# Two-layer decoder trunk on eight cores: four sets of tap matrices are built beside the first down projection and two beside the output projection, and the norms' chain runs in another order

## The chip, the cores and the metric

The kernel runs on all 8 cores of one Trainium2 chip, as one launch. The cores don't exchange anything: each computes 128 of the 1024 positions, with 32 more positions before them as a halo where a later step needs them (160 in all). The metric is the device time of the slowest core in microseconds (us); lower is better. Five engines work side by side on a core: TensorE (PE, matrix products), VectorE (DVE), ScalarE (ACT), GpSimd (POOL) and SyncE (SP, which only issues loads here). Each runs its own list of instructions in order and waits on semaphores for the others.

## What is computed

Layer 0 is a mixer (gated spatial part and sparse attention) with an output projection, then a SwiGLU feed-forward block. Layer 1 is a convolution module, then another such block. After each of the four sub-layers comes `x = LayerNorm(ALPHA * x + sublayer(x))`, and the convolution module has a fifth LayerNorm of its own:

```python
def conv_module(x, w_in, b_in, dw_w, dw_b, ln_g, ln_b, w_out, b_out):
    C = w_out.shape[0]
    h = x @ w_in + b_in
    h = h[..., :C] * jax.nn.sigmoid(h[..., C:])
    h = lax.conv_general_dilated(h, dw_w[:, None, :], window_strides=(1,),
                                 padding=[(CONV_WIDTH - 1, 0)],
                                 dimension_numbers=('NWC', 'WIO', 'NWC'),
                                 feature_group_count=C) + dw_b
    h = jax.nn.silu(layer_norm(h, ln_g, ln_b))
    return h @ w_out + b_out

def swiglu(x, w_gate, w_up, w_down):
    return (jax.nn.silu(x @ w_gate) * (x @ w_up)) @ w_down

def reference(...):
    for layer in range(DEPTH):
        ...                      # y = hybrid_mixer(x, ...) or conv_module(x, ...)
        x = layer_norm(ALPHA * x + y, norm_mix_g[layer], norm_mix_b[layer])
        f = swiglu(x, ffn_w_gate[layer], ffn_w_up[layer], ffn_w_down[layer])
        x = layer_norm(ALPHA * x + f, norm_ffn_g[layer], norm_ffn_b[layer])
    return x
```

D_MODEL is 1024, the hidden width 2816, the convolution has 31 taps per channel. Everything is float32.

## The kernel before

**Tiles.** Channels lie on the 128 partitions, positions along the free axis: an activation is 8 tiles of 128 channels x 160 positions (128 positions from the convolution's output on). The residual stream is `res`.

**Weights in two parts.** Each weight chunk (128 x 1024 float32, 512 KB) is loaded by SP into one of 9 raw buffers (`w_raw`, `late_raw`). ACT rounds it to the high part (`w_hi` or `late_hi`, L389), then DVE subtracts to get the low part in bfloat16 (`w_lo` or `late_lo`, L398). I call the second one a split. When it is done, SP may load the next chunk into that raw buffer; SP goes through the chunks in order. Each product is a pass over the high parts (L629) and one over the low parts (L636). How far the splits run ahead of the products is a table, `linear_ahead`; `upto(n)` in the programs of ACT and DVE means "do all splits up to chunk n here".

**An output of a projection with a norm behind it** (`w_out`, `down0`, `conv_out`, `down1`; 8 outputs each). When PE has finished output m, DVE adds it to `res` in two steps (L1483, then L1488, or L1485 in `conv_out`), prepares the next tile (L1494: ALPHA * res - shift), and adds a square to a running sum (L1430). ACT squares `res` (L1142). In DVE's `outputs`, the splits for later chunks stand ahead of the adds of each output.

**The norm's chain.** PE takes means over channels by multiplying with a constant matrix `mean_w`: `norm_share` for `res` (L780), `norm_squares` for the squares (L789 the running sum, L791 and L794 single squares). Squares 0 to 5 are in the running sum, 6 and 7 come singly. Behind it ACT copies the mean (L1147) and squares it (L1148), DVE centers tile 0 (L1440), forms the variance (L1456), centers tiles 1 to 3, ACT takes the root (L1150), DVE the reciprocal (L1460). Then each tile goes through DVE (L1445), ACT (L1161, L1162) and DVE (L1451), and PE starts the next products tile by tile. There are five norms, 0 to 4: behind `w_out`, `down0`, the convolution, `conv_out` and `down1`. `stay_busy` (L505) are matmuls whose results nobody reads.

**Tap matrices.** For tile c of the convolution PE applies the first `PE_TAPS[c]` taps as products with diagonal matrices (L827); DVE does the others. POOL builds the diagonals with affine selects (L1664, four taps each): 4 selects for tiles 0 to 4, 5 for tiles 5 and 6, 6 for tile 7. In POOL's program the sets of tiles 1, 2, 5 and 6 come as soon as attention is over, beside `w_out`; then `norm_casts(0)` (8 casts behind norm 0), the set of tile 0 once the second `gate0` product is done, the sets of 3 and 4 once the last `up0` product is done, beside `down0`; then `norm_casts(1)`; the set of 7 during the convolution. PE's `taps(c)` waits for a count, by the place of c in `DIAG_ORDER`.

## Time and profile before

| | us |
|---|---|
| median of 3 runs (584.74 to 599.45) | 586.47 |
| the profiled execution | 585.28 |
| its span on the slowest core (core 3) | 582.5 |
| spans of the 8 cores | 579.7 to 582.5 |

| engine, core 3 | busy us | share |
|---|---|---|
| PE | 523.5 | 90% |
| DVE | 446.2 | 77% |
| ACT | 370.6 | 64% |
| POOL | 59.8 | 10% |

| chain of work that ended last | share of the span |
|---|---|
| PE | 55% |
| DVE | 25% |
| issue (waiting for nothing the profile shows) | 9% |
| ACT | 7% |
| DMA | 3% |

Times below are us from the start of the span. The stages that matter: `w_out` ends and norm 0 runs from about 204 to 230, `gate0`/`up0` to 308, `down0` and norm 1 to 358, the convolution and norm 2 to 437, `conv_out` and norm 3 to 472, `gate1`/`up1` to 540, `down1` and norm 4 to the end. In a row of the timeline the first number is the start, the second the time from start to end; x8 is eight instructions merged; what stands in brackets is how long the engine had been idle and what ended it. Consecutive instructions of one engine overlap by some hundredths of a microsecond.

### The profile page before, as it was taken

What the parts mean: (1) busy time and instruction counts of PE and PEld (TensorE: products, weight loads), DVE (VectorE), ACT (ScalarE), POOL (GpSimd) and SP (SyncE); (2) the same over time, 40 slices, a digit from 0 to 9 for tenths busy, and PEclk for the clock granted to TensorE, in tenths of its full rate; (3) what the DMA queues carried; (4) which work ended last, traced back from release to release, by engine and by line L of the source; (5) the groups of instructions that cost most, each with busy time, mean ns of one, the idle gap of its engine ahead of it and who ended that gap; (6) DMA issues with size and microseconds to landing.
All of it is one profiled execution on the core that took longest, in us unless ns stands there. A gap on an engine that the chain in (4) does not pass through costs nothing.

```text
span 582.5 us, 11679 instructions; the slowest of 8 cores (579.7 to 582.5 us)
## 1 busy us (share of the span) xinstructions
PE 523.5 (90%) x4436; PEld 459.9 (79%) x4436; DVE 446.2 (77%) x902; ACT 370.6 (64%) x699; POOL 59.8 (10%) x120
## 2 busy tenths in 40 slices
PE   5999999969888997999998997899798699997994
PEld 3657897746566686999998997898788699997993
DVE  2654403586887588899996997799986889999695
ACT  3453414578667656798885857624437589898773
POOL 5100000231000170200005001002001010000000
PEclk8799999999998998999999998999899799999898
DMA  8880466788121086599998794352441639999961
GB/s 236 227 280 1 146 128 132 163 143 232 38 55 55 1 250 221 160 299 339 330 301 249 230 321 160 109 167 88 145 145 38 181 113 311 338 343 308 324 183 36
DMA packets 39843, 109.61 MB, mean 188 GB/s; under 512 B 3667, under 2 KB 14803, under 8 KB 39619
## 3 DMA queue, kind: packets, MB, share of 16 engines
q1 hardware_dynamic: 39040, 106.41, 60.1%
q0 software_dynamic: 640, 2.09, 1.4%
q8 instruction: 35, 0.57, 0.4%
q10 hardware_dynamic: 108, 0.38, 0.2%
q14 instruction: 20, 0.16, 0.1%
HBM read 108.26 MB, written 0.60 MB: 187 GB/s over the span
## 4 chain that ended last, share of the span: by engine, by line
PE 55%; DVE 25%; issue 9%; ACT 7%; DMA 3%; SPq 0%; POOL 0%; DVEq 0%; ACTq 0%
PE ps L629 19%; PE ps L636 9%; DVE w_lo L398 8%; PE ps L537 5%; PE ps L563 4%; PE ps L827 3%; PE ps L742 3%; ACT w_hi L389 3%; PE ps L545 2%; PE ps L728 2%; PE ps L569 2%; DMA w_raw<-in_x_t 2%; DMA w_raw<-in_weights 1%; DVE late_lo L398 1%; PE ps L587 1%
## 5 line engine op out<-in xcount | busy, mean ns | idle before, releaser
L398 DVE TENSOR_TENSOR w_lo<-w_raw,w_hi 128x1024 bf16<-128x1024 f32 x81 | 98.5, 1233 | 18.8 <-ACT w_hi L389 18.4
L389 ACT CAST w_hi<-w_raw 128x1024 fp32r<-128x1024 f32 (+1 forms) x85 | 86.4, 1035 | 13.4 <-DMA w_raw<-in_weights 8.6
L398 DVE TENSOR_TENSOR w_lo<-late_raw,w_hi 128x1024 bf16<-128x1024 f32 x75 | 90.9, 1222 | 4.8 <-ACT w_hi L389 4.6
L629 PE MATMUL ps<-act_r,w_hi 128*128 128x320 f32 (+1 forms) x480 | 86.7, 321 | 3.1 <-DVE q_f L1291 2.0
L389 ACT CAST w_hi<-late_raw 128x1024 fp32r<-128x1024 f32 x75 | 77.3, 1041 | 4.4 <-PE ps L636 4.4
L629 PEld LDWEIGHTS ps<-act_r,w_hi 128*128 128x128 f32 (+1 forms) x480 | 72.2, 190 | 4.2 <-DVE q_f L1291 2.4
L629 PE MATMUL ps<-act_r_m,w_hi 128*128 128x256 f32 x352 | 53.8, 294 | 2.0 <-DVE act_r_m L1451 2.0
L629 PE MATMUL ps<-h_r,w_hi 128*128 128x320 f32 (+1 forms) x304 | 48.1, 310 | 5.1 <-ACT w_hi L389 4.4
L629 PEld LDWEIGHTS ps<-h_r,w_hi 128*128 128x128 f32 x304 | 43.8, 199 | 6.4 <-ACT w_hi L389 5.4
L629 PEld LDWEIGHTS ps<-act_r_m,w_hi 128*128 128x128 f32 x352 | 46.6, 193 | 2.5 <-issue 2.3
L636 PE MATMUL ps<-act_b,w_lo 128*128 128x160 bf16 (+1 forms) x480 | 42.4, 234 | 2.7 <-DVE w_lo L398 2.7
L1664 POOL TENSOR_SCALAR_AFFINE_SELECT diag<-cols 128x512 f32<-128x512 f32 (+1 forms) x36 | 27.1, 791 | 163.8 <-PE ps L636 70.7
L636 PEld LDWEIGHTS ps<-act_b,w_lo 128*128 128x128 bf16 (+1 forms) x480 | 32.0, 98 | 8.4 <-DVE w_lo L398 3.2
L827 PE MATMUL ps<-conv_x,diag 128*128 128x128 f32 x274 | 34.9, 290 | 4.2 <-issue 4.2
L537 PE MATMUL ps<-x_r,w_hi 128*128 128x512 f32 (+1 forms) x128 | 33.7, 418 | 5.3 <-DVE x_r L395 3.1
L827 PEld LDWEIGHTS ps<-conv_x,diag 128*128 128x128 f32 x274 | 33.9, 205 | 4.6 <-issue 4.5
L537 PEld LDWEIGHTS ps<-x_r,w_hi 128*128 128x128 f32 x128 | 25.0, 205 | 15.1 <-DVE x_r L395 6.9
L742 PE MATMUL ps<-probs_t,v_sel_win 128*64 128x128 f32 x256 | 24.1, 295 | 5.8 <-ACT probs_t L1082 3.1
L505 PE MATMUL ps<-ident_b 128*128 128x128 bf16 x272 | 23.0, 247 | 5.6 <-DVE rstd L1456 2.7
L1142 ACT ACTIVATE square<-res 128x160 f32<-128x160 f32 (+1 forms) x32 | 10.3, 323 | 27.3 <-DVE res L1488 20.5
L636 PE MATMUL ps<-act_b_m,w_lo 128*128 128x128 bf16 x352 | 26.4, 221 | 0.0
L505 PEld LDWEIGHTS ps<-ident_b 128*128 128x128 bf16 x272 | 20.2, 113 | 7.7 <-DVE rstd L1456 3.7
(244 smaller groups left out, 1021.0 us busy)
## 6 DMA issues: line engine op xcount, KB each, us to landing
w_raw<-in_weights SPq DMA_DIRECT2D x94, 512.0 KB, 6.3
late_raw<-in_weights SPq DMA_DIRECT2D x88, 512.0 KB, 6.6
w_raw<-in_x_t SPq DMA_DIRECT2D x8, 512.0 KB, 5.9
nbias<-bias_scratch SPq DMA_DIRECT2D x6, 512.0 KB, 13.1
w<-in_w SPq DMA_DIRECT2D x1, 1024.0 KB, 10.1
nbias_late<-bias_scratch SPq DMA_DIRECT2D x2, 512.0 KB, 18.4
nbias<-bias_scratch SPq DMA_DIRECT2D x8, 112.0 KB, 9.3
res<-in_x_own POOLq DMA_DIRECT2D x1, 640.0 KB, 8.6
```

The source lines that it names most:

```text
L389: nc.scalar.copy(out, raw).then_inc(hi_done, 1)
L398: e.tensor_tensor(lo_part(c, 0, c.cols), raw, hi_part(c, 0, c.cols), ALU.subtract).then_inc(c.lo[0], 1)
L505: nc.tensor.matmul(ps[:, b, 0:P], ident_b[:], ident_b[:], start=True, stop=True)
L537: nc.tensor.matmul(ps[:, banks[h], 0:n], hi_part(c, k * P, (k + 1) * P), x_r[:, x, k, t0 + h * n:t0 + (h + 1) * n], start=(k == 0 and x == ...
L545: last = nc.tensor.matmul(ps[:, banks[h], 0:n], lo_part(c, k * P, (k + 1) * P), x_b[:, k, t0 + h * n:t0 + (h + 1) * n], start=False, stop= ...
L563: nc.tensor.matmul(out, x_r[:, x, k, t * P:(t + 1) * P], hi_part(c, *cut), start=(k == 0 and x == 0), stop=False)
L569: last = nc.tensor.matmul(out, x_b[:, k, t * P:(t + 1) * P], lo_part(c, *cut), start=False, stop=(k == KT - 1))
L629: nc.tensor.matmul(ps[0:m, b, 0:2 * t], hi_part(c, o_, o_ + m), x(k)[0], start=(k == 0), stop=False)
L636: last = nc.tensor.matmul(ps[0:m, b, 0:t], lo_part(c, o_, o_ + m), x(k)[1], start=False, stop=(k == tiles - 1))
L742: last = nc.tensor.matmul(ps[at % 2 * DH:(at % 2 + 1) * DH, b, 0:P], v, probs_t[0:w, gi % 3, j * P:(j + 1) * P], start=(at < 2), stop=(at ...
L827: last = nc.tensor.matmul(taps_sum(c), diag[c][:, j, :], conv_x[:, c, CONV_W - 1 - j:CONV_W - 1 - j + TM], start=(j == 0), stop=(j == PE_T ...
L1664: last = nc.gpsimd.affine_select(out=diag[c][:, at:at + n, :], in_=cols[:, t0:t0 + n].unsqueeze(2).broadcast_to([P, n, P]), compare_op=ALU ...
```

## The change

Four edits, in all five norms or in the order of work:

- **Squares.** The running sum takes one square fewer (0 to 4); PE adds squares 5, 6 and 7 singly, so one more pair of matmuls and one DVE add fewer per norm.
- **Order behind the sums.** ACT squares the mean first and copies it second; DVE forms the variance before it centers anything, then centers tiles 0 to 2, and the rest between the scalings.
- **Splits held back.** In DVE's `outputs` the splits are capped by `held`; one of those left waits behind the last add, the others come at the end of the norm.
- **Tap matrices.** The sets of 5 and 6 move on POOL from `w_out` to `down0`, behind those of 3 and 4.

```diff
@@ tensor_program, norm_squares
-            pe.wait_ge(ln_sqsum, (KT - 3) * (e + 1))
+            pe.wait_ge(ln_sqsum, (KT - 4) * (e + 1))
             nc.tensor.matmul(ps[:, 7, 0:t], mean_w[:], sq_sum[:, 0:t], start=True, stop=False)
-            pe.wait_ge(ln_sq, KT * e + KT - 1)
-            nc.tensor.matmul(ps[:, 7, 0:t], mean_w[:], square[:, KT - 2, 0:t], start=False, stop=False)
+            for k in (KT - 3, KT - 2):
+                pe.wait_ge(ln_sq, KT * e + k + 1)
+                nc.tensor.matmul(ps[:, 7, 0:t], mean_w[:], square[:, k, 0:t], start=False, stop=False)
             norm_share(e, KT - 1)
...
-    DIAG_ORDER = (1, 2, 5, 6, 0, 3, 4, 7)
+    DIAG_ORDER = (1, 2, 0, 3, 4, 5, 6, 7)
@@ scalar_program, norm
+            nc.scalar.activation(rstd[:, 0:t], ps[:, 6, 0:t], ACT.Square).then_inc(ln_mean, 1)
             nc.scalar.copy(mean[:, 0:t], ps[:, 6, 0:t]).then_inc(ln_mean, 1)
-            nc.scalar.activation(rstd[:, 0:t], ps[:, 6, 0:t], ACT.Square).then_inc(ln_mean, 1)
@@ vector_program, norm
-            centered(0)
-
-            dve.wait_ge(ln_mean, 2 * e + 2)
             dve.wait_ge(ln_sums, 2 * e + 2)
             nc.vector.tensor_tensor(rstd[:, 0:t], ps[:, 7, 0:t], rstd[:, 0:t], ALU.subtract).then_inc(ln_var, 1)
-            for k in range(1, 4):
+            dve.wait_ge(ln_mean, 2 * e + 2)
+            for k in range(3):
                 centered(k)
...
-                if k + 4 < KT:
-                    centered(k + 4)
+                if k + 3 < KT:
+                    centered(k + 3)
@@ vector_program, outputs
+            held = linear_ahead[STEP[name, KT - 3]] if name.endswith("_out") else linear_ahead[STEP[name, KT - 1]] - (name == "down0")
             for m in range(KT):
-                upto(linear_ahead[STEP[name, m]], dve)
+                upto(min(linear_ahead[STEP[name, m]], held), dve)
...
-                if m >= 3:
+                if 3 <= m < KT - 1:
                     square_sum(e, m - 2)
+            upto(min(linear_ahead[STEP[name, KT - 1]], held + 1), dve)
             norm(e)
@@ vector_program, the convolution
-                    if c >= 3:
+                    if 3 <= c < KT - 1:
                         square_sum(2, c - 2)
@@ pool_program
-        for c in (1, 2, 5, 6):
+        for c in (1, 2):
             diagonals(c)
         norm_casts(0)
         pool.wait_ge(lin_full, STEP["gate0", 1] + 1)
         diagonals(0)
         pool.wait_ge(lin_full, STEP["up0", FT - 1] + 1)
-        diagonals(3)
-        diagonals(4)
+        for c in (3, 4, 5, 6):
+            diagonals(c)
         norm_casts(1)
```

**POOL, from the end of attention to the convolution.** The names are the sets in the order of their memory: `diag_122` to `diag_125` are those of tiles 1, 2, 5, 6, and `diag_126` to `diag_128` those of 0, 3, 4. Before:

```order
L1664 AFFINE_SELECT diag_123<-cols 128x512 x3
L1664 AFFINE_SELECT diag_123<-cols 128x384
L1664 AFFINE_SELECT diag_124<-cols 128x512 x4
L1664 AFFINE_SELECT diag_124<-cols 128x384
L1664 AFFINE_SELECT diag_125<-cols 128x512 x4
L1664 AFFINE_SELECT diag_125<-cols 128x384
L1595 CAST act_b<-res 128x160 x8
L1664 AFFINE_SELECT diag_126<-cols 128x512 x3
```

Now, from the last set beside `down0` on:

```order
L1665 AFFINE_SELECT diag_128<-cols 128x512 x3
L1665 AFFINE_SELECT diag_128<-cols 128x384
L1665 AFFINE_SELECT diag_124<-cols 128x512 x4
L1665 AFFINE_SELECT diag_124<-cols 128x384
L1665 AFFINE_SELECT diag_125<-cols 128x512 x4
L1665 AFFINE_SELECT diag_125<-cols 128x384
L1596 CAST act_b<-res 128x160 x8
```

Ten selects (`diag_124`, `diag_125`) have left the stretch ahead of the first eight casts and stand ahead of the next eight.

**DVE, the last two outputs of `w_out` and norm 0.** Before:

```order
L1430 TENSOR_TENSOR sq_sum<-sq_sum,square 128x160
L398 TENSOR_TENSOR w_lo<-late_raw,w_hi 128x1024
L1483 TENSOR_TENSOR res<-res,ps 128x160
L1488 TENSOR_TENSOR res<-res,ps 128x160
L1494 SCALAR_TENSOR_TENSOR res<-res,shift 128x160
L1430 TENSOR_TENSOR sq_sum<-sq_sum,square 128x160
L1483 TENSOR_TENSOR res<-res,ps 128x160
L1488 TENSOR_TENSOR res<-res,ps 128x160
L1430 TENSOR_TENSOR sq_sum<-sq_sum,square 128x160
L1440 TENSOR_TENSOR res<-res,mean 128x160
L1456 TENSOR_TENSOR rstd<-ps,rstd 128x160
L1440 TENSOR_TENSOR res<-res,mean 128x160 x3
```

Now:

```order
L1431 TENSOR_TENSOR sq_sum<-sq_sum,square 128x160
L1483 TENSOR_TENSOR res<-res,ps 128x160
L1488 TENSOR_TENSOR res<-res,ps 128x160
L1494 SCALAR_TENSOR_TENSOR res<-res,shift 128x160
L1431 TENSOR_TENSOR sq_sum<-sq_sum,square 128x160
L1483 TENSOR_TENSOR res<-res,ps 128x160
L1488 TENSOR_TENSOR res<-res,ps 128x160
L398 TENSOR_TENSOR w_lo<-late_raw,w_hi 128x1024
L1454 TENSOR_TENSOR rstd<-ps,rstd 128x160
L1441 TENSOR_TENSOR res<-res,mean 128x160 x3
```

The split has moved from ahead of output 6 to behind output 7, the last add of squares is gone, and the variance stands ahead of all centering. In `down0` the second of two splits ahead of output 7 moves in the same way.

**DVE, the last outputs of `conv_out` and norm 3.** Before, from the adds of output 5 on:

```order
L1485 SCALAR_TENSOR_TENSOR res<-ps,cols,res 128x128
L1494 SCALAR_TENSOR_TENSOR res<-res,shift 128x128
L1430 TENSOR_TENSOR sq_sum<-sq_sum,square 128x128
L398 TENSOR_TENSOR w_lo<-late_raw,w_hi 128x1024
L1483 TENSOR_TENSOR res<-res,ps 128x128
L1485 SCALAR_TENSOR_TENSOR res<-ps,cols,res 128x128
L1494 SCALAR_TENSOR_TENSOR res<-res,shift 128x128
L1430 TENSOR_TENSOR sq_sum<-sq_sum,square 128x128
L398 TENSOR_TENSOR w_lo<-late_raw,w_hi 128x1024
L1483 TENSOR_TENSOR res<-res,ps 128x128
L1485 SCALAR_TENSOR_TENSOR res<-ps,cols,res 128x128
L1430 TENSOR_TENSOR sq_sum<-sq_sum,square 128x128
```

Now, from the adds of output 6 on, and the end of the norm:

```order
L1483 TENSOR_TENSOR res<-res,ps 128x128
L1485 SCALAR_TENSOR_TENSOR res<-ps,cols,res 128x128
L1494 SCALAR_TENSOR_TENSOR res<-res,shift 128x128
L1431 TENSOR_TENSOR sq_sum<-sq_sum,square 128x128
L1483 TENSOR_TENSOR res<-res,ps 128x128
L1485 SCALAR_TENSOR_TENSOR res<-ps,cols,res 128x128
L398 TENSOR_TENSOR w_lo<-late_raw,w_hi 128x1024
L1454 TENSOR_TENSOR rstd<-ps,rstd 128x128
...
L398 TENSOR_TENSOR w_lo<-late_raw,w_hi 128x1024 x2
L398 TENSOR_TENSOR w_lo<-w_raw,w_hi 128x1024 x2
```

Two splits have left the outputs; one stands behind the last add, the other at the norm's end, where four now come in a row instead of three.

## Rows read from the trace of the kernel before

**Rows 1.** Timeline of POOL: start, length, instruction

```profile
201.26 13.44 POOL L1664 TENSOR_SCALAR_AFFINE_SELECT diag<-cols 128x512 f32<-128x512 f32 x18 [58.69 <-PE ps L742]
...
308.80 7.39 POOL L1664 TENSOR_SCALAR_AFFINE_SELECT diag<-cols 128x512 f32<-128x512 f32 x8 [67.06 <-PE ps L636]
```

**Rows 2.** Groups of DVE by shape, 204 to 215.9: count | busy us, mean ns

```profile
L398 DVE TENSOR_TENSOR w_lo<-w_raw,w_hi 128x1024 bf16<-128x1024 f32 x3 | 4.8, 1585 | 0.0
L1494 DVE SCALAR_TENSOR_TENSOR res<-res,shift 128x160 f32<-128x160 f32 x3 | 2.1, 714 | 0.0
```

**Rows 3.** The same groups, 216 to 224.2

```profile
L398 DVE TENSOR_TENSOR w_lo<-late_raw,w_hi 128x1024 bf16<-128x1024 f32 x3 | 3.7, 1220 | 0.0
...
L1430 DVE TENSOR_TENSOR sq_sum<-sq_sum,square 128x160 f32<-128x160 f32 x4 | 1.3, 320 | 0.0
L1494 DVE SCALAR_TENSOR_TENSOR res<-res,shift 128x160 f32<-128x160 f32 x4 | 1.3, 318 | 0.0
```

**Rows 4.** Timeline of w_out: outputs 1, 3, 5, 6, 7 on DVE, then norm 0

```profile
210.28 0.31 DVE L1483 TENSOR_TENSOR res<-res,ps 128x160 f32<-128x160 f32 x1
...
215.70 0.31 DVE L1483 TENSOR_TENSOR res<-res,ps 128x160 f32<-128x160 f32 x1
...
220.08 0.31 DVE L1483 TENSOR_TENSOR res<-res,ps 128x160 f32<-128x160 f32 x1
220.17 0.73 PE L636 MATMUL ps<-cat_b,w_lo 128*128 128x160 bf16 x8
...
223.34 0.32 DVE L1483 TENSOR_TENSOR res<-res,ps 128x160 f32<-128x160 f32 x1
223.69 0.32 DVE L1488 TENSOR_TENSOR res<-res,ps 128x160 f32<-128x160 f32 x1
...
225.28 0.59 PE L794 MATMUL ps<-square,mean_w 128*128 128x160 f32 x2
...
226.04 0.32 DVE L1456 TENSOR_TENSOR rstd<-ps,rstd 128x160 f32<-128x160 f32 x1
```

**Rows 5.** Timeline of PE in w_out: high parts of outputs 2 and 3

```profile
206.42 1.44 PE L629 MATMUL ps<-cat_r,w_hi 128*128 128x320 f32 x8
...
208.47 1.44 PE L629 MATMUL ps<-cat_r,w_hi 128*128 128x320 f32 x8
```

**Rows 6.** Timeline, end of down0 and norm 1

```profile
351.33 0.32 DVE L1488 TENSOR_TENSOR res<-res,ps 128x160 f32<-128x160 f32 x1
...
352.93 0.43 PE L794 MATMUL ps<-square,mean_w 128*128 128x160 f32 x2
...
353.69 0.32 DVE L1456 TENSOR_TENSOR rstd<-ps,rstd 128x160 f32<-128x160 f32 x1
```

**Rows 7.** Timeline, end of conv_out, norm 3 and the start of gate1/up1

```profile
457.15 0.81 PE L636 MATMUL ps<-act_b_m,w_lo 128*128 128x128 bf16 x8
...
459.94 0.35 DVE L1485 SCALAR_TENSOR_TENSOR res<-ps,cols,res 128x128 f32<-128x128 f32 x1
...
462.51 0.28 DVE L1456 TENSOR_TENSOR rstd<-ps,rstd 128x128 f32<-128x128 f32 x1
...
472.85 2.35 DVE L398 TENSOR_TENSOR w_lo<-w_raw,w_hi 128x1024 bf16<-128x1024 f32 x2
...
475.12 0.41 DVE L1565 TENSOR_TENSOR sum_f<-ps,half 128x256 f32<-128x256 f32 x1
```

**Rows 8.** Windows: length, PE, PEld, DVE, ACT, POOL busy; PEclk, DMA share, GB/s

```profile
318.00:320.00 2.00, 2.00 (x33) 2.00 (x31) 0.64 (x2) 0.00 (x0) 0.00 (x0) 1.00 0.86 256
...
359.00:360.00 1.00, 1.00 (x5) 1.00 (x5) 0.87 (x3) 1.00 (x4) 0.50 (x2) 0.50 0.00 0
...
510.00:520.00 10.00, 10.00 (x110) 9.59 (x107) 10.00 (x15) 9.40 (x18) 0.00 (x0) 1.00 1.01 342
```

**Rows 9.** The chain in order of time: first products behind norms 0 and 1

```profile
230.35 7.28 PE ps L629 x48
...
358.00 8.81 PE ps L629 x48
```

More of the change, by code:

```diff
@@ L1428, in square_sum @@
             if k > 1:
-                dve.wait_ge(ln_sqsum, (KT - 3) * e + k - 1)
+                dve.wait_ge(ln_sqsum, (KT - 4) * e + k - 1)
             nc.vector.tensor_tensor(sq_sum[:, 0:t], square[:, 0, 0:t] if k == 1 else sq_sum[:, 0:t], square[:, k, 0:t],
```

## The prediction

> **What bounds the kernel now.** I read the page first, then the chain, then the timeline around each norm, then windows of busy time. The chain that ended last runs for 55% on PE and 25% on DVE (the second table above), so no single engine bounds the whole; each stage has to be asked. In `gate0`/`up0` and in `down0` from output 2 on, PE runs without a gap, and nothing of the change lies on its path. What the change touches are the stretches where PE waits for DVE. The first is `w_out`: PE needs 2.05 us per output when nothing holds it (208.47 - 206.42, [rows 5]), but DVE's adds of outputs 1 to 3 come 2.71 us apart ((215.70 - 210.28)/2) and those of 3 to 5 come 2.19 us apart [rows 4]. At the end PE has finished all products at 220.90, and DVE adds the last output only until 224.01 [rows 4]. So DVE is the bound of `w_out`, and the norm hangs on its last add. The others are the norms' chains, `conv_out`, and the start of `gate1`/`up1`.
>
> **POOL beside `w_out`.** DVE's interval falls from 2.71 to 2.19 when POOL's 18 selects end at 214.70 [rows 1], although an add of squares (0.24) joins it there. The same operations show it: with POOL at work a split takes 1585 ns and L1494 714 ns [rows 2]; without it 1220 and 318 ns [rows 3]. So each DVE instruction with two inputs in SBUF pays 0.37 to 0.40 us beside a select, 0.76 per output. With 8 selects of 13.44/18 = 0.75 us, POOL ends at 201.26 + 6.0 = 207.2, just ahead of the first such instruction at 207.6.
> The Trainium skill states, in "SBUF — State Buffer", section "Who interferes with whom", that VectorE with two SBUF inputs contends with a GpSimd instruction that reads SBUF, and that the loser blocks for the whole instruction. The rows agree on who is slowed, but not on the size: 0.4 us against a select's 0.75. With a whole select for each of the six splits and L1494 that are freed, the saving would be 6 x 0.75 = 4.5 us instead of 2.3, and the total 2.2 us larger. The rows decide.
>
> **Term 1, outputs 1 to 7 of `w_out`.** Output 1's add now comes after two undisturbed instructions: 210.28 - 1.07 = 209.21 (0.4 for each of split and L1494, 0.27 for the norm's first subtraction and the shorter queue). Outputs 2 and 3 follow 2.19 - 0.24 = 1.95 apart (no add of squares yet), 4 and 5 at 2.19. The split ahead of output 6 is gone, so 6 and 7 follow 1.06 apart, which is what 7 shows today, having no split ahead of it. The last add starts at 209.21 + 2 x 1.95 + 2 x 2.19 + 2 x 1.06 = 219.61 instead of 223.34: **-3.73**. PE follows: from 208.47 with 2.05 per output it starts the products of output 7 at 216.67 and ends at 218.7, ahead of the add. If PE bound it from somewhere in between, it would be at most 0.9 later; if the selects' slowing had another cause, only the split's 1.14 remains. Range of the term: -1.1 to -3.7.
>
> **Term 2, from the last add to the variance.** Today 224.01 to 226.04, 2.03 us [rows 4]: the last add of squares (0.24) delays PE's four pairs of matmuls (0.27 us from start to start), and the variance (L1456) waits behind tile 0's centering. Now the running sum and squares 5 and 6 are ready early, so only two pairs stand behind the last add. ACT's square (0.37 with its wait) and PE's last pair (0.59, L794) make about 1.0 us. Beside them DVE does the moved split, 1.14 from the last add: the variance starts 1.06 after the add, **-0.97**. The split's cover is gone if PE is faster, so this is also the floor. Behind the variance the root, two ACT casts and the reciprocal keep their spacing. Norm 0 together: **-4.7**.
>
> **Norm 1.** PE ends `down0` itself, so the adds don't move. Its pairs can start 0.5 us sooner, minus the extra pair of 0.27 that now fills a wait: L794 moves from 352.93 to about 352.4 and the variance from 353.69 to about 353.0 [rows 6]. The moved split starts at 351.6 and ends at 352.8, just in time. **-0.7** (0 to -0.8).
>
> **Norm 2.** The 32 idle matmuls ahead of the sums end when the last square is ready, so PE is the bound: the extra pair (0.22) takes what the missing add gives, and only the variance's earlier place remains. **-0.25** (0 to -0.4).
>
> **Norm 3.** Two splits of 1.135 us each leave the outputs (x2 from 472.85 to 475.12, [rows 7]). But PE ends the product of output 7 only at 457.96, so the last add ends at 458.65 instead of 460.29: -1.65, not -2.3. From there to the variance it is 1.35 instead of 2.22 (462.51 - 460.29), as in term 2 with slower pairs: the variance comes 2.5 sooner. Then one split more stands at the norm's end, and the first sum of `gate1`/`up1` (L1565 at 475.12) is queued behind it on DVE, as it is today. From there DVE is busy without a gap (10.00 of 10, [rows 8]), so the 1.135 is paid in full. **-1.35** (-0.4 if PE's pairs run at half clock).
>
> **Norm 4.** As norm 1, with nothing behind it that could take it back: **-0.75** (0 to -0.8).
>
> **Ten selects beside `down0`.** POOL's first eight there run from 308.80 to 316.19 in both kernels [rows 1]; the next ten take 0.75 us each at the rate beside `w_out` and 0.92 at the rate of those eight (7.39/8), so until 323.7 to 325.4. Between 318 and 320 DVE is busy for 0.64 us of 2 and PE for all of it [rows 8]; two splits started at 322.1 can then be slowed by 0.4 each, with about 0.8 us before PE reaches their chunks. I take **0**; if the cover is gone it costs up to 0.8 once, and if PE waited for each of the ten, 10 x 0.4 = 4. The set of tile 5 is needed by PE only at 409, and the casts behind the selects at 357.
>
> **Held splits and loads.** A raw buffer freed later means a load issued later: in `conv_out` one load moves from 459.7 to about 470.4. Loads run at a share of 1.01 and 342 GB/s in the next stage [rows 8], so it starts with one chunk (1.53 us at that rate) less in hand, partly made up by the earlier start. ACT shows no wait for a load there today: **0**, at most 1.5.
>
> **Sum.** -4.7 - 0.7 - 0.25 - 1.35 - 0.75 = -7.75 us. On the profiled execution that is 585.28 - 7.75 = 577.5; that execution lies 1.2 below the median of 586.47, which gives 578.7. I forecast **578.3**.
>
> **The rivals.**
> - *The clock eats part of it.* Behind norm 1 the first 48 products take 8.81 us, behind norm 0 7.28 [rows 9], and PE's granted clock in the first of these stands at 0.50, its lower level of 1.2 GHz [rows 8], after a stretch in which PE had worked about half the time. Behind norm 0 today the same fall comes while PE runs idle matmuls, where it costs nothing. Norm 0 now comes sooner, and the fall can land on its 48 products: +1.5; on norm 3's pairs, another +0.9. Time 579.8 to 580.8. For it: every norm still leaves PE half idle. Against: the idle stretch ahead of norm 0's sums shrinks from 3.1 to 1.5 us. The Trainium skill, "TensorE: Matmul & The Clock Gate", section "What's actually happening", says the array falls to 1.2 GHz when it has been idle; by that rule either direction is open, since norm 1's fall can vanish too (-1.5, 576.8).
> - *The selects' part doesn't come.* PE or ACT, not DVE, takes over in `w_out`, and term 1 is -1.5 to -2.8: 579.3 to 580.6. Against: PE's 2.05 and ACT's one cast and one square (1.4) are below 2.19.
> - *The selects hurt `down0`.* Ten selects at 0.4 on the path: 582.3. It needs PE to wait on every one of the slowed splits; the rows give DVE room.
> - *Slower than before.* The loads become the bound of `gate1`/`up1` and `down1`. About 59 chunks follow; to lose 7.75 us each must take 0.13 us longer than the 1.53 at 342 GB/s, so from below 315 GB/s on it decides: at 300 GB/s (1.75) 59 x 0.22 = 13 us, 591. For it: the share is 1.01. Against: bytes and order of the loads are unchanged, and one chunk's deficit is paid once.
> - *Nothing moves*, because another core is bound elsewhere: spans differ by only 2.8 us, so a gain of 5 or more shows.
>
> **Chances.** Forecast with its spread (577 to 579.5) 0.50; clock or a smaller term 1 (579.5 to 581) 0.27; better than forecast, by norm 1's clock or a larger contention gain (575 to 577) 0.12; selects hurt, 581 to 584, 0.07; no change or slower 0.04. The range 575.5 to 581.5 leaves out about 1 to 2 in 10. Two per cent, about what a measurement can tell from no change, is 11.7 us, so faster means below 574.7 (from 586.47), which needs more than every term at its best end and norm 1's clock on top: 0.05. Slower takes the loads: 0.02. Within two per cent: 0.93.
>
> **What would show it.** Right: DVE's adds of outputs 2 to 5 of `w_out` evenly 1.95 to 2.2 apart, the variance of norm 0 near 221.3, splits there at 1.22; POOL's long row beside `down0` as 18 selects until 322 to 325, with PE gapless there; the first sum of `gate1`/`up1` about 7 us sooner. Wrong: a wait of PE for DVE inside `down0`, a wait of ACT for a load behind 480, or a granted clock of 0.5 under the first 48 products behind norm 0.

## The result and the profile after

| | before | changed |
|---|---|---|
| median, us | 586.47 (584.74 to 599.45; a fourth run took 615.08) | 578.1 (4 runs, 577.29 to 580.43) |
| ratio, 95% interval | | 0.987 [0.9847, 0.9892] |
| the profiled execution, us | 585.28 | 577.29 |
| its spans on the 8 cores | 579.7 to 582.5 | 571.1 to 575.5 |

The changed kernel is 1.3% faster, 7.6 us of 586.47. The forecast was 578.3 with a range of 575.5 to 581.5. The change lies within two per cent, but not within the noise: the interval is a quarter of a per cent wide on either side.

The page of the slowest core, which is now core 7 (busy times, then shares of the chain that ended last):

```profile
PE 519.9 (90%) x4446; PEld 457.1 (79%) x4446; DVE 445.7 (77%) x897; ACT 370.9 (64%) x699; POOL 59.6 (10%) x120
...
PE 57%; DVE 24%; issue 8%; ACT 7%; DMA 3%; SPq 0%; POOL 0%; ACTq 0%; DVEq 0%
```

As before no engine bounds the whole. POOL's timeline on core 7, against [rows 1]: attention ends 1.55 later on this core than on core 3 of before, so all its times are to be read from 202.81, not from 201.26. Lines L1480 to L1494 have the same numbers in both kernels; the variance is L1454 here, PE's last pair L795, POOL's selects L1665.

```profile
202.81 5.50 POOL L1665 TENSOR_SCALAR_AFFINE_SELECT diag<-cols 128x512 f32<-128x512 f32 x8 [59.80 <-PE ps L742]
...
307.42 15.42 POOL L1665 TENSOR_SCALAR_AFFINE_SELECT diag<-cols 128x512 f32<-128x512 f32 x18 [67.06 <-PE ps L636]
```

DVE's groups in `w_out` from 207.5 to 217.5, against [rows 2]: a split takes 1218 ns instead of 1585, and L1494 320 instead of 714.

```profile
L398 DVE TENSOR_TENSOR w_lo<-w_raw,w_hi 128x1024 bf16<-128x1024 f32 x2 | 2.4, 1218 | 0.0
L1494 DVE SCALAR_TENSOR_TENSOR res<-res,shift 128x160 f32<-128x160 f32 x5 | 1.6, 320 | 0.0
```

The timeline of `w_out` and norm 0 on core 7, against [rows 4]: outputs 1, 2, 3, 4, 6 and 7 on DVE, the held split, PE's mean pair of tile 7 and its last pair of squares, ACT's square of the mean, the variance.

```profile
210.76 0.32 DVE L1483 TENSOR_TENSOR res<-res,ps 128x160 f32<-128x160 f32 x1
...
212.72 0.31 DVE L1483 TENSOR_TENSOR res<-res,ps 128x160 f32<-128x160 f32 x1
...
214.68 0.32 DVE L1483 TENSOR_TENSOR res<-res,ps 128x160 f32<-128x160 f32 x1
...
216.87 0.32 DVE L1483 TENSOR_TENSOR res<-res,ps 128x160 f32<-128x160 f32 x1
...
220.13 0.31 DVE L1483 TENSOR_TENSOR res<-res,ps 128x160 f32<-128x160 f32 x1
...
221.18 0.31 DVE L1483 TENSOR_TENSOR res<-res,ps 128x160 f32<-128x160 f32 x1
...
221.77 1.22 DVE L398 TENSOR_TENSOR w_lo<-late_raw,w_hi 128x1024 bf16<-128x1024 f32 x1
...
222.30 0.43 PE L780 MATMUL ps<-res,mean_w 128*128 128x160 f32 x2
...
222.57 0.43 PE L795 MATMUL ps<-square,mean_w 128*128 128x160 f32 x2
222.77 0.30 ACT L1148 ACTIVATE rstd<-ps 128x160 f32<-128x160 f32 x1 [0.55 <-PE ps L780]
...
223.12 0.33 DVE L1454 TENSOR_TENSOR rstd<-ps,rstd 128x160 f32<-128x160 f32 x1
```

The intervals from output 1 to 4 are 1.96, 1.96 and 2.19, and the one from 6 to 7, without a split, is 1.05: the forecast's 1.95, 2.19 and 1.06. Norm 1 on core 7, against [rows 6]: last add, held split, PE's last pair, variance (now 1.66 behind the add, 2.36 before).

```profile
350.07 0.32 DVE L1488 TENSOR_TENSOR res<-res,ps 128x160 f32<-128x160 f32 x1
350.31 1.22 DVE L398 TENSOR_TENSOR w_lo<-w_raw,w_hi 128x1024 bf16<-128x1024 f32 x1
...
351.19 0.43 PE L795 MATMUL ps<-square,mean_w 128*128 128x160 f32 x2
...
351.73 0.33 DVE L1454 TENSOR_TENSOR rstd<-ps,rstd 128x160 f32<-128x160 f32 x1 [0.20 <-ACT rstd L1148]
```

`conv_out`, norm 3 and the start of `gate1`/`up1` on core 7, against [rows 7]: PE's high parts of output 7, the last add, its split, the variance, four splits (two merged rows; three before, two of them in the row shown), the first sum.

```profile
451.03 1.19 PE L629 MATMUL ps<-act_r_m,w_hi 128*128 128x256 f32 x8
...
453.96 0.35 DVE L1485 SCALAR_TENSOR_TENSOR res<-ps,cols,res 128x128 f32<-128x128 f32 x1
454.23 1.21 DVE L398 TENSOR_TENSOR w_lo<-late_raw,w_hi 128x1024 bf16<-128x1024 f32 x1
455.36 0.28 DVE L1454 TENSOR_TENSOR rstd<-ps,rstd 128x128 f32<-128x128 f32 x1
...
464.59 2.35 DVE L398 TENSOR_TENSOR w_lo<-late_raw,w_hi 128x1024 bf16<-128x1024 f32 x2
466.87 2.35 DVE L398 TENSOR_TENSOR w_lo<-w_raw,w_hi 128x1024 bf16<-128x1024 f32 x2
469.13 0.41 DVE L1566 TENSOR_TENSOR sum_f<-ps,half 128x256 f32<-128x256 f32 x1
```

Windows of core 7, columns as in [rows 8]: the first products behind norm 0, and `gate1`/`up1`.

```profile
228.00:230.00 2.00, 2.00 (x9) 2.00 (x8) 1.76 (x7) 2.00 (x6) 0.65 (x3) 0.50 0.73 297
...
508.00:518.00 10.00, 10.00 (x110) 9.37 (x109) 10.00 (x16) 8.87 (x18) 0.00 (x0) 1.00 1.01 340
```

The granted clock is 0.50 under the products behind norm 0 of this core, and the way to norm 1's products is 1.53 us longer than on the other seven. Behind norm 1, where cores 1, 3 and 5 lost about as much before ([rows 9] show core 3), no core loses it now.

**A ruler for all runs.** A stage's end depends on when attention ended on that core (199 to 205 us), so the stages are measured from mark to mark, each mark a start in the timeline: **A** POOL's first select behind attention to the add (L1483) of output 7 of `w_out`; **B** from there to norm 0's variance; **C** the first product behind norm 0 to that behind norm 1; **D** to that behind norm 2; **E** to the add of output 7 of `conv_out`; **F** to norm 3's variance; **G** to the first sum of `gate1`/`up1`; **H** to norm 4's variance. Between B and C lie 4.30 to 4.32 us in every run but `b_write` (4.18) and `c_idle` (4.36 and 4.41 on two cores). One number means that the cores lie close to it, nearly always within 0.04 and never over 0.1; "all" is from the first mark to the last, mean over the cores. In some executions a pair of cores or more has a granted clock of 0.81 for a long stretch (in the profile of `a_pool` cores 2 and 3, from 235 to 396) and takes some per cent longer; ratios leave such executions out where others are on record (before: 599.45 and 615.08), and the rows of `a_pool` and `b_write` are those of the six other cores.

| run | A | B | C | D | E | F | G | H | all |
|---|---|---|---|---|---|---|---|---|---|
| before | 22.08 | 2.70-3.05 | 127.65 | 78.37-79.93 | 21.70 | 2.46-3.18 | 12.61 | 99.08-100.17 | 372.44 |
| changed | 18.37 (one 18.55) | 1.94 | 127.08 (one 128.61) | 78.08-78.19 | 19.46-20.09 | 1.73 | 13.75 | 98.35-99.49 | 364.49 |
| a_pool | 19.50 | 2.77-3.63 | 127.77 | 78.36-79.92 | 21.70 | 3.17 | 12.61 | 99.04-99.15 | 371.14 |
| a_held | 20.94 | 2.71 | 127.67 (one 129.22) | 78.36 | 19.43-20.45 | 2.45-2.85 | 13.74 | 99.07-99.41 | 369.73 |
| a_chain | 22.08 | 1.93 | 126.98 | 78.11-78.40 | 21.69 | 1.66 | 12.62 | 98.34-99.40 | 368.40 |
| d_sq | 22.08 | 2.16 (one 3.22) | 127.20 (one 128.72) | 78.30 | 21.70 | 1.75-2.07 | 12.61 | 98.54-99.04 | 369.47 |
| b_write | 19.50 | 2.71-3.63 | 127.77 | 78.36-79.71 | 21.70 | 2.46-3.18 | 12.60 | 99.04-100.07 | 370.01 |
| c_poolidle | 19.51 (one 19.62) | 2.71 | 127.77 (one 129.31) | 78.38-78.46 | 21.72 | 2.46-3.17 | 12.61 | 99.06-100.03 | 369.32 |
| c_late | 18.37 | 1.94 | 127.21 (one 128.75) | 78.12 (one 79.71) | 19.43-20.45 | 1.71-2.63 | 13.75 | 98.37-99.49 | 364.67 |
| c_held4 | 17.47 | 2.01 | 127.22 (two 128.60) | 78.13 (one 79.69) | 19.43-20.45 | 1.71-2.62 | 13.75 | 98.37-99.51 | 363.81 |
| c_idle | 18.37 | 1.93 | 127.08 | 78.10-79.78 | 19.44 | 1.72 | 13.75 | 98.37-99.46 | 364.05 |
| d_after | 18.37 | 1.93 | 127.08 (one 127.20) | 78.08-79.72 | 20.01-20.44 | 1.72-2.68 | 13.75 | 98.55-99.51 | 365.10 |
| d_combo | 17.48 | 2.01 | 127.22 | 78.12-78.47 | 19.42 | 1.71 | 13.74 | 98.36 | 362.58 |
| d_best | 17.48 | 2.01 | 127.22 | 78.10 | 19.43 | 1.72 | 13.74 | 98.37-100.31 | 362.93 |

Where a stage from B on has a range, the granted clock was at 0.50 for some microseconds on the cores with the longer values, or lay there at another place. The longer values of A (18.55, 19.62) and those of 4.36 and 4.41 have no such stretch under them, and their cause is open.

### The profile page after: what moved, and what is told of

It reads as the page before. It is cut to its first block, busy times and chain, and to the rows that moved or that the text cites. A ratio compares the mean times of both kernels' runs of the same rounds, so it can differ in the third digit from the quotient of the medians.

```text
span 575.5 us, 11689 instructions; the slowest of 8 cores (571.1 to 575.5 us)
## 1 busy us (share of the span) xinstructions
PE 519.9 (90%) x4446; PEld 457.1 (79%) x4446; DVE 445.7 (77%) x897; ACT 370.9 (64%) x699; POOL 59.6 (10%) x120
## 4 chain that ended last, share of the span: by engine, by line
PE 57%; DVE 24%; issue 8%; ACT 7%; DMA 3%; SPq 0%; POOL 0%; ACTq 0%; DVEq 0%
PE ps L629 19%; PE ps L636 9%; DVE w_lo L398 8%; PE ps L537 5%; PE ps L563 4%; PE ps L742 3%; PE ps L828 3%; ACT w_hi L389 3%; PE ps L728 2%; PE ps L545 2%; PE ps L569 2%; DMA w_raw<-in_x_t 2%; DVE late_lo L398 1%; PE ps L780 1%; DMA w_raw<-in_weights 1%
## 5 line engine op out<-in xcount | busy, mean ns | idle before, releaser
L629 PEld LDWEIGHTS ps<-h_r,w_hi 128*128 128x128 f32 x304 | 42.5, 193 | 7.3 <-ACT w_hi L389 5.9
L1665 POOL TENSOR_SCALAR_AFFINE_SELECT diag<-cols 128x512 f32<-128x512 f32 (+1 forms) x36 | 27.2, 794 | 164.9 <-PE ps L636 72.3
L537 PEld LDWEIGHTS ps<-x_r,w_hi 128*128 128x128 f32 x128 | 26.2, 213 | 14.0 <-DVE x_r L395 5.4
L505 PE MATMUL ps<-ident_b 128*128 128x128 bf16 x272 | 20.8, 230 | 8.5 <-ACT x_r L389 2.3
L505 PEld LDWEIGHTS ps<-ident_b 128*128 128x128 bf16 x272 | 17.9, 103 | 10.6 <-DVE rstd L1454 3.0
L728 PE MATMUL ps<-ident,probs 128*128 128x128 f32 (+1 forms) x138 | 24.2, 294 | 1.9 <-DVE probs L1343 1.7
```

What stands on the lines that cost most here:

```text
L505: nc.tensor.matmul(ps[:, b, 0:P], ident_b[:], ident_b[:], start=True, stop=True)
L537: nc.tensor.matmul(ps[:, banks[h], 0:n], hi_part(c, k * P, (k + 1) * P), x_r[:, x, k, t0 + h * n:t0 + (h + 1) * n], start=(k == 0 and x == ...
L629: nc.tensor.matmul(ps[0:m, b, 0:2 * t], hi_part(c, o_, o_ + m), x(k)[0], start=(k == 0), stop=False)
L728: last = nc.tensor.transpose(ps[0:w, b, j * P:(j + 1) * P], probs[:, u % 2, c0:c0 + w], ident[:])
L1665: last = nc.gpsimd.affine_select(out=diag[c][:, at:at + n, :], in_=cols[:, t0:t0 + n].unsqueeze(2).broadcast_to([P, n, P]), compare_op=ALU ...
```

## The experiments

**One part alone, and writes in place of selects.**

`a_pool` is the move of the tap matrices alone:

```diff
-    DIAG_ORDER = (1, 2, 5, 6, 0, 3, 4, 7)
+    DIAG_ORDER = (1, 2, 0, 3, 4, 5, 6, 7)
@@ pool_program
-        for c in (1, 2, 5, 6):
+        for c in (1, 2):
...
-        diagonals(3)
-        diagonals(4)
+        for c in (3, 4, 5, 6):
+            diagonals(c)
```

> The kernel before with the move of the tap matrices alone (sets 5 and 6 built beside the first down projection). My theory: it acts only through DVE's instructions in the output projection. The splits there take 1.22 us instead of 1.585 throughout, the add of output 1 starts 1.07 sooner and outputs 1 to 3 come 1.95 apart instead of 2.71: the time from the first select to the last add falls by 2.6 us, nothing moves at the four later norms (0 beside the down projection), and the kernel gets 2.6 us faster. Rival 1, selects hurt the down projection: the 48 products behind norm 1 come 0.8 to 4 us later counted from those behind norm 0. Rival 2, DVE is not the bound of the output projection once the selects are gone: less than 1.5 us.

All runs of `a_pool` had such cores, so its ratio of 1.0199 [1.0126, 1.0272] says nothing on the edit; the stages do. A fell by 2.58, as forecast, and C rose by 0.12. But B rose to 3.63 on five of the six cores. Core 4, timeline of PE:

```profile
220.84 0.54 PE L780 MATMUL ps<-res,mean_w 128*128 128x160 f32 x2 [1.42 <-DVE res L1488]
222.22 0.87 PE L789 MATMUL ps<-sq_sum,mean_w 128*128 128x160 f32 x2 [0.85 <-DVE sq_sum L1430]
222.89 0.74 PE L791 MATMUL ps<-square,mean_w 128*128 128x160 f32 x2
```

The windows of the same core, columns as in [rows 8]:

```profile
220.00:222.00 2.00, 0.54 (x2) 0.30 (x2) 1.93 (x8) 0.46 (x2) 0.00 (x0) 1.00 1.06 363
222.00:224.00 2.00, 1.78 (x7) 1.81 (x8) 0.08 (x1) 0.21 (x1) 0.00 (x0) 0.53 0.96 340
```

PE stood idle for 1.42 and 0.85 us, the clock fell, and the four pairs, all on the path, took 0.53 each from start to start instead of 0.27. The clock gives back 0.9 of the 2.6. Over all stages the part brings only 1.3, since more cores than before also have longer values in D and F.

`a_held` is the held splits alone (the three lines with `held` of the diff).

> The kernel before with the held splits alone. My theory: the last add of the output projection comes 1.14 us sooner (one split less), the last add of conv_out 1.65 us sooner, of which the split that now stands behind norm 3 takes 1.14 back, so the first sum of gate1/up1 gains 0.5; norms 1 and 4 don't move, since PE ends the down projections. Sum -1.65 us. Rival: the held split behind the last add delays the variance here, where the old chain stands (centering tile 0 first), so that norm 0 gains less than 1.14 and norms 1 and 4 lose up to 0.6 each: about 0 in all. A rival for conv_out: PE can give only 0.5 to 1.0 there, and the whole of norm 3 is then a loss.

Ratio 0.9923 [0.9893, 0.9953]. A fell by 1.14, B stayed at 2.71, G rose by 1.13, and norms 1 and 4 (C, H) didn't move, as forecast. E fell by 2.26 on three cores, not by 1.65; on the other five by 1.25 to 1.75. So the forecast floor from PE's product of output 7 isn't one of work. The rival (a split delays the old chain) is out: B doesn't move, because ACT's copy of the mean (L1147) is later than the split's end. Core 0, timeline of DVE:

```profile
222.28 1.22 DVE L398 TENSOR_TENSOR w_lo<-late_raw,w_hi 128x1024 bf16<-128x1024 f32 x1
223.93 0.33 DVE L1440 TENSOR_TENSOR res<-res,mean 128x160 f32<-128x160 f32 x1 [0.42 <-ACT mean L1147]
224.17 0.32 DVE L1456 TENSOR_TENSOR rstd<-ps,rstd 128x160 f32<-128x160 f32 x1
```

`a_chain` is the change of squares and order alone, and `d_sq` the squares without the order.

> The kernel before with the change of the squares and of the order behind the sums, without held splits and without the tap matrices' move. My theory: last add to variance in norm 0 from 2.03 to 1.1 us (-0.9), norm 1 -0.7, norm 2 -0.25, norm 3 -0.85, norm 4 -0.75, sum -3.5 us. Rival: without the held split nothing fills DVE there and the gain of norm 0 is larger, but the extra pair of matmuls in norm 2 and norm 3 takes it back (norm 2 0, norm 3 -0.4): sum -2.8. If the three parts add up, this one, the move alone and the held splits alone give -7.75 together by the terms on record; the whole change measured 1.3% or 7.6 us.

> The kernel before with the change of the squares alone (the running sum takes squares 0 to 4, PE adds 5, 6 and 7 singly), without the change of the order. By the terms on record the two together bring last add to variance in norm 0 from 2.70 to 1.94 us (start to start). My theory: the squares bring most of it, since PE's pairs wait 0.85 us for the last add of squares: 2.70 to 2.2, and norm 1's products come 0.5 sooner behind norm 0's (127.15 instead of 127.65). Rival: the variance still waits behind tile 0's centering and ACT's copy, so the squares alone give 0.2 or less, and the order is what counts.

`a_chain`: ratio 0.9906 [0.9871, 0.9941] (`d_sq` has two runs, of 581.8 and 624.55, and no ratio). B 1.93 (-0.77), C -0.67, D -0.26, F 1.66 (-0.80 against the shortest of before), H -0.74 (shortest to shortest): -3.2, and more on cores that had lost clock before. `d_sq`: B 2.16, so the squares bring 0.54 of it and the order 0.23; C -0.45 by the squares and -0.22 by the order. Without a held split B is 1.93, with one 1.94: the split costs nothing there. What the variance waits for in `a_chain` is ACT's square of the mean, and that waits for PE's mean pair of tile 7, which is queued behind the pairs of squares. In norm 3 the held split does set the variance, by a little: F is 1.72 with it and 1.66 without.

The three parts bring -1.30, -2.71 and -4.04 over all stages, together -8.05; the whole change -7.95. These means hold the clock's jumps, which fall differently in each run, so the near agreement is partly chance. Stage by stage, with the shortest value of each, the parts add up as well: A -3.72 against -3.71 in the whole change, B -0.77 against -0.76, C -0.53 against -0.57, E -2.27 against -2.24, H -0.79 against -0.73.

`b_write` is `a_pool` with six constant writes of POOL over the memory of sets 5 and 6, beside `w_out`:

```diff
         for c in (1, 2):
             diagonals(c)
+        for c in (5, 6):
+            for _ in range(3):
+                pool_wait(nc.gpsimd.memset(diag[c][:], 0.0))
```

> The kernel with the move of the tap matrices alone, but where the selects of tiles 5 and 6 stood beside the output projection POOL writes six times a constant over the same memory (an instruction that reads nothing from SBUF), about as long in all. Theory A, the slowed DVE instruction competes with POOL's reads: splits there at 1.22 us and L1494 at 0.32, and the time of the move alone (-2.6 us). Theory B, any work of POOL slows DVE: splits at about 1.6 as long as POOL writes, and the time of before. What the kernel computes is unchanged.

Core 4, timeline of POOL:

```profile
206.83 13.08 POOL L1677 MEMSET diag<- 128x2432 f32 x6
```

DVE's groups beside it, 208 to 219.5:

```profile
L398 DVE TENSOR_TENSOR w_lo<-late_raw,w_hi 128x1024 bf16<-128x1024 f32 x3 | 3.7, 1217 | 0.0
...
L1494 DVE SCALAR_TENSOR_TENSOR res<-res,shift 128x160 f32<-128x160 f32 x6 | 1.9, 318 | 0.0
```

POOL was busy until 219.9, and nothing on DVE was slower; A is 19.50, as in `a_pool`. Theory A holds: POOL at work doesn't slow DVE while it only writes, and its selects, which also read SBUF, do. What else a select does differently from a constant write isn't separated by this run. The ratio is 0.9946 [0.9911, 0.998]. The Trainium skill, "SBUF — State Buffer", section "Who interferes with whom", states that a DVE instruction with two SBUF inputs contends with a GpSimd instruction that reads SBUF, not with one that only writes it; `a_pool`, the kernel before and this run show both halves. That the loser blocks for a whole instruction, which the prediction carried over from there, the rows don't bear out: a split takes 0.37 us more beside selects of 0.75 beside `w_out`, and at most 0.43 more (1.65) beside `down0`.

**The changed kernel with one edit.**

`c_idle` has more idle matmuls, 12 for 8 at each step of a norm's chain, and 20 for 8 twice in `conv_out`:

```diff
-                    stay_busy(7, BUSY)
+                    stay_busy(7, BUSY + 4)
...
                     if m == first == AT_ONCE:
-                        stay_busy(7, BUSY)
+                        stay_busy(7, BUSY + (12 if k in (2, 3) else 0))
```

> The changed kernel with more idle matmuls where PE waits: 12 instead of 8 at each of the four steps of a norm's chain, and 20 instead of 8 beside the shares of tiles 2 and 3 in conv_out, where the trace of the changed kernel shows PE idle for 1.2 us twice and the granted clock at 0.50 under the products of output 7 on seven of eight cores. Theory, the clock falls because PE stands idle there: no core has the fall, the products of output 7 take 1.19 us instead of 2.06 everywhere, the stretch from conv_out's first product to the variance of norm 3 falls from 21.75 to 21.17, no core's 48 products behind norm 0 take 8.81; in all -0.6 us on most cores and about -1.5 on the slowest. Rival: the clock falls whatever PE does there (a budget of the chip), and the time stays; or the added matmuls delay real ones: +0.2 to +0.8 per norm.

The timeline of PE in the changed kernel, core 0, ahead of the high parts of output 7:

```profile
446.65 0.79 PE L780 MATMUL ps<-res,mean_w 128*128 128x128 f32 x2 [1.18 <-DVE res L1485]
447.24 1.06 PE L505 MATMUL ps<-ident_b 128*128 128x128 bf16 x8
448.06 2.06 PE L629 MATMUL ps<-act_r_m,w_hi 128*128 128x256 f32 x8
```

Its window:

```profile
448.00:450.00 2.00, 2.00 (x12) 1.91 (x11) 1.93 (x9) 1.25 (x3) 0.00 (x0) 0.50 0.79 182
```

The same place in `c_idle`, core 0:

```profile
447.24 1.28 PE L505 MATMUL ps<-ident_b 128*128 128x128 bf16 x20
449.03 0.49 PE L780 MATMUL ps<-res,mean_w 128*128 128x128 f32 x2 [0.52 <-DVE res L1485]
449.36 0.61 PE L505 MATMUL ps<-ident_b 128*128 128x128 bf16 x8
449.78 1.20 PE L629 MATMUL ps<-act_r_m,w_hi 128*128 128x256 f32 x8
```

And its window, at a granted clock of 1.00:

```profile
448.00:450.00 2.00, 1.48 (x22) 1.30 (x20) 1.96 (x6) 1.12 (x3) 0.00 (x0) 1.00 0.77 225
```

E is 19.44 on all eight cores, and no core loses clock behind norm 0. Two cores lost it elsewhere, in the convolution (D 79.8, where PE had stood idle for 3.4 and 2.3 us), so the mean over all stages fell by only 0.44. Ratio 0.9823 [0.9804, 0.9842]. The rival that the clock falls whatever PE does is out at the places that were filled; that a fall comes at another place instead isn't.

`c_poolidle` is `a_pool` with idle matmuls in the wait ahead of the pairs:

```diff
+            if e == 0:
+                stay_busy(7, 2 * BUSY)
             norm_share(e, KT - 2)
+            if e == 0:
+                stay_busy(7, BUSY)
             norm_squares(e)
```

> The move of the tap matrices alone, with 16 idle matmuls ahead of the mean's matmul of tile 6 in the output projection and 8 behind it, where PE stood idle for 1.42 and 0.85 us. Theory: in the move alone the granted clock fell to 0.50 under the four pairs behind the last add, and last add to variance took 3.63 us instead of 2.71, which gave back 0.92 of the 2.57 gained; with the idle time filled it is 2.71 again, and the products behind norm 0 start 22.2 + 4.3 us after the first select on every core. Rival: the 3.63 has another cause than the clock (it stays 3.63 at a granted clock of 1.0), or the idle matmuls delay the pairs.

Core 4, the same pairs as above, at a granted clock of 1.00:

```profile
221.62 0.51 PE L789 MATMUL ps<-sq_sum,mean_w 128*128 128x160 f32 x2 [0.40 <-DVE sq_sum L1434]
221.96 0.43 PE L791 MATMUL ps<-square,mean_w 128*128 128x160 f32 x2
```

B is 2.71 on every core. The cause of the 3.63 was the clock, and with PE's idle time filled the clock didn't fall there. One core lost it behind the chain instead (C 129.31). Ratio 0.9948 [0.9932, 0.9964]. The Trainium skill, "TensorE: Matmul & The Clock Gate", section "What's actually happening", puts it so that activity releases the throttle; this run and `c_idle` agree.

`c_late` starts the selects one output later: `STEP["down0", 0]` in place of `STEP["up0", FT - 1]` in POOL's wait.

> The changed kernel, where the selects beside the first down projection start one output later, when PE has finished its output 0. Theory: the selects cost 0.10 us in the changed kernel (127.08 against 126.98 us between the products behind norm 0 and norm 1), because POOL starts just as DVE prepares the first products of the down projection; started later they fall into DVE's free time: -0.1 us, norm 1's products 126.98 behind norm 0's. Rival: they slow the splits wherever they lie, and the last of them reach norm 1's chain or the casts behind it: +0.1 to +1.

The theory was wrong: C is 127.21, not 126.98 (ratio 0.9886 [0.983, 0.9941]). Output 0 is added 87.62 us behind the first product behind norm 0 instead of 88.65 (PE's wait of 0.66 for L1561 is gone), but now the selects lie beside the splits of outputs 1 to 4. Core 0, DVE's adds of outputs 1, 2 and 3 in `c_late`, 5.86 and 5.85 apart:

```profile
317.56 0.31 DVE L1483 TENSOR_TENSOR res<-res,ps 128x160 f32<-128x160 f32 x1
...
320.27 3.22 DVE L398 TENSOR_TENSOR w_lo<-late_raw,w_hi 128x1024 bf16<-128x1024 f32 x2
323.42 0.30 DVE L1483 TENSOR_TENSOR res<-res,ps 128x160 f32<-128x160 f32 x1
...
329.27 0.31 DVE L1483 TENSOR_TENSOR res<-res,ps 128x160 f32<-128x160 f32 x1
```

In the changed kernel the same core has 4.22 between them (320.28, 324.50, 328.73). The selects are nearly free in the changed kernel because they end before output 1 is added, not because DVE has room anywhere in `down0`.

`c_held4` holds one more split back in `w_out`: `KT - 4` for `KT - 3` in `held`, for this projection.

> The changed kernel with one more split held back in the output projection (the cap stands at output 4 instead of 5), so that one stands behind norm 0's chain instead. Theory: DVE still sets the last add by some tenths; it comes 0.6 to 0.9 us sooner (first select to last add 17.5 to 17.8 instead of 18.37, the floor being PE's end of output 7), and behind norm 0 DVE has room for the split, so the whole gains 0.6 to 0.9. Rival: PE is already the bound or takes over at once (0), or the split behind the chain delays the first sums of gate0/up0 by 1.13 and PE waits for their banks: +0.3 to +1.

A fell by 0.90, B rose by 0.07, and C by 0.14 (one split more behind the chain): -0.7 net, as forecast. Ratio 0.9846 [0.9823, 0.9869], which doesn't tell it from the changed kernel; the stages do. DVE's last add now waits for PE:

```profile
218.06 0.32 DVE L1483 TENSOR_TENSOR res<-res,ps 128x160 f32<-128x160 f32 x1 [0.15 <-PE ps L636]
```

**Together, beside the changed kernel on one chip.** `d_after` is the changed kernel again; `d_combo` is `c_idle` with `c_held4`; `d_best` adds

```diff
@@ the convolution
+                    if c >= 6:
+                        stay_busy(4, 40 if c == 6 else 26)
                     taps(c)
@@ ahead of outputs("down1")
+            if layer:
+                stay_busy(7, 24)
```

> The changed kernel once more, beside the others on the same chip, so that they can be compared with it directly. Expected: a ratio of 0.987 as before; last add to variance 1.94 us in norm 0 on every core; the granted clock of 0.50 under the products of output 7 of conv_out on most cores, so that conv_out's first product to the variance of norm 3 takes 21.6 to 21.8 there and 21.17 where it doesn't fall.

> The changed kernel with both edits that gained: more idle matmuls in the norms and in conv_out, and one more split held back in the output projection. If their gains are independent (0.6 from the clock, 0.7 from the split), it is 1.3 us faster than the changed kernel on most cores and 1.5 to 2.5 on the slowest; if the clock's falls only move to other places, 0.7.

> The same with idle matmuls at two more places where a trace shows PE idle and then the granted clock at 0.50: 40 ahead of the taps of tile 6 and 26 ahead of those of tile 7 in the convolution (idle for 3.37 and 2.32 us, after which two of eight cores lost 1.6 us), and 24 ahead of the second down projection (idle for 2.03 us, a fall at 529 on all cores). Theory, the idle time brings the fall: no core has 79.7 us between the products behind norm 1 and norm 2, and the last norm comes 0.3 to 1.0 sooner on the cores that had 99.4 us to it; 1 to 2 us on the slowest core. Rival: in the second down projection the waits for loads set the time (0 there), and the added matmuls delay the taps (+0.3 to +1).

| | median, us | ratio to before | interval |
|---|---|---|---|
| d_after | 578.72 | 0.9877 | 0.9848 to 0.9906 |
| d_combo | 575.49 | 0.9814 | 0.9797 to 0.983 |
| d_best | 574.78 | 0.9814 | 0.9791 to 0.9837 |

`d_after` repeats the changed kernel, but for two cores that lost clock under norm 3's pairs as well (F 2.68). `d_combo` beats both kernels, the changed one by 3.2 us in the median. Its gain in the stages is 2.5 us on the mean core (365.10 to 362.58), more than the 1.3 forecast: no core loses clock at norms 0 to 3, E is 19.42 everywhere, and H is 98.36 on every core. In `down1` the clock still falls, but early: on core 0 it stands at 0.50 from 525 to 532, where PE waits 3.0 us for ACT's roundings anyway; in the kernel before it was 535 to 538 on core 0. `d_best` holds the clock in the convolution: in `d_combo` it falls there on all eight cores (from about 409), in `d_best` on none, and D is 78.11 instead of 78.31 in the mean. In `down1` it doesn't fall on four cores, but comes late on three (0.50 from 533 on core 3, H 100.31), so `d_best` isn't told from `d_combo`. Whether its 24 matmuls there move the fall, or chance does, stays open.

## Why the prediction was right or wrong

The mechanisms of most terms held, and the sum lies near the time. The reading that a change of this size can't be told from none failed, and so did the steps that gave the floors behind two last adds.

- **What counts as no change: this step failed.** "Two per cent, about what a measurement can tell from no change" doesn't hold for this kernel: its ratio is known to about 0.25%, so a change of 1.3% is told from none at once. The chance of 0.93 stood on what lies within two per cent; as a chance of seeing no difference it was wrong, and by its own sum of -7.75 the forecast was of a faster kernel.
- **w_out, term 1 (-3.73): right, in both parts.** A fell by 3.71 on seven cores and 3.53 on core 3. The selects bring 2.58 of it (forecast 2.59), the held split 1.14 (1.14). PE's end of output 7, which the forecast put at 218.7 or 17.4 behind the first select, is where `c_held4` stops, at 17.47. The rival "the selects' part doesn't come" is out.
- **Last add to variance, term 2 (-0.97): too large.** It was -0.76 against the shortest of before (2.70). Two steps failed. "The split's cover is gone if PE is faster, so this is also the floor": the split isn't the floor (1.94 with it, 1.93 without). "So only two pairs stand behind the last add": on core 7 the last add ends at 221.85, but PE is still at the pairs of squares 5 and 6 and starts the mean pair of tile 7 only at 222.30. ACT's square of the mean follows it, from 222.77 to 223.07, and the variance starts at 223.12, 1.94 behind the start of the last add, where the forecast had 1.73 (0.67 to the end of L1488, as before, and 1.06).
- **Norm 1 (-0.7) and selects beside `down0` (0): right but for a tenth.** The chain alone brings 0.67, the selects cost 0.12 in `a_pool` and 0.10 in the whole. The reason given, slack of 0.8 us at two splits, was right in that place only, as `c_late` shows. Of the signs of being wrong, a new wait of PE for DVE inside `down0` didn't come (0.66 us, as before), nor a wait of ACT for a load behind 480.
- **Norm 2 (-0.25) and norm 4 (-0.75): right**, -0.26 (D, 78.37 to 78.11 in `a_chain`, shortest to shortest) and -0.73 (H, shortest to shortest).
- **Norm 3 (-1.35): mis-sized, and its floor misread.** The variance came 2.75 sooner on the mean core instead of 2.5, less 1.14 paid back as said: -1.6. "PE ends the product of output 7 only at 457.96" took a reading at a granted clock of 0.50 as PE's work: the eight matmuls of the high parts took 2.06 us there and 1.19 at 1.00. It held in numbers by luck (E fell by 1.60 on core 3, forecast 1.65), since seven of eight cores lost the clock there again. With the clock held, E falls by 2.26 in `c_idle`, DVE's full two splits.
- **Held splits and loads (0): right.** H is the same in `a_held` as in `a_pool` (99.07 and 99.04), and the DMA share is 1.01 in both kernels, at 342 and 340 GB/s.
- **The clock: both directions came.** I weighed a fall behind norm 0 (+1.5) against norm 1's vanishing (-1.5). In the profiled execution the first hit one core, the one that sets the span, and the second helped three. I had named the clock a rival of the change; `a_pool` shows that it is part of the price of an edit: made alone, the move loses 0.9 of its 2.6 at the next pairs.
- **The closeness of the total is partly luck.** 577.29 stands beside the sum's 577.5, but term 2 was 0.2 too large and norm 3 0.25 too small. On the slowest cores (3 before, 7 now) the stages fell by 8.54, attention ended 1.55 later, and 1.0 of the gain lies outside the cores' spans (585.28 against 582.5 before, 577.29 against 575.5 now).

## What to carry to other kernels

Read a floor (an engine's end of a product) only together with the granted clock of its window; the same eight matmuls took 1.19 or 2.06 us here. When an edit shortens the work ahead of a reduction on TensorE, look at how long TensorE now idles before it, and try to fill that with matmuls nobody reads: here it gave a lone edit back the 0.9 us that it had lost, and it was part of a faster kernel. In this kernel the selects of GpSimd belonged where VectorE had no splits to do, and one output later was already wrong; constant writes beside the splits cost nothing.

## What the runs showed of the hardware that was not expected

- The stages repeat from core to core and run to run mostly within 0.05 us of some 127, but for jumps, most of them of 0.6 to 1.6 us and the longest 1.9 (H in `d_best`); each of these had a granted clock of 0.50 under it.
- Which core has the jump changes between executions of one kernel: core 7 behind norm 0 (C 128.61) in one profile of the changed kernel, core 6 behind norm 1 (D 79.72) in the next. A single profile of a single core would have shown either as an effect of the edit.
- POOL's writes at 2.2 us each (13.08/6) cost DVE nothing; its selects cost each two-input split beside them 0.37 to 0.43 us, and a select beside DVE's splits in turn takes 0.86 us (15.42/18) instead of 0.69 (5.50/8).
- A fall of the clock costs by where it lands: 1.5 us on products behind a norm, 0.6 on output 7 of `conv_out`, nothing where PE waits for others (`down1` in `d_combo`).
